# A hybrid encoder layer on eight cores: the last convolution tile's order, and the first tile's statistics three steps earlier

## What was changed

In the last tile of wave 1 two convolution groups follow each of the first four gate projections, and the last four gate projections come behind them. The convolution's store is issued ahead of the first half of the gates' store, and in the last tile between the two halves. The statistics of tile 0 move from steps 6 and 7 to 3 and 4, and the layer norm's chunks begin at step 6 in place of 9. The release of the two banks, the arithmetic on the statistics and the store of the normed tile move with them.

```diff
-STAT_STEP = 6
+STAT_STEP = 3
...
-LN0_FIRST = 9
+LN0_FIRST = 6
...
+def wave1_order(j):
+
+    if j < NT - 1:
+        return [(kind, i) for i in range(8) for kind in ("cg", "cv")]
+    o = []
+    for i in range(4):
+        o.extend([("cg", i), ("cv", 2 * i), ("cv", 2 * i + 1)])
+    return o + [("cg", i) for i in range(4, 8)]
...
@@ SyncE
+                if j > 0:
+                    store_hc(j - 1)
                 e.wait_ge(cgate_done, 8 * j + 4)
                 e.dma_start(out=cg_d[j, :, 0:4, :], in_=cgs[:, 0:4, :]).then_inc(cg_out[0], 16)
-                if j > 0:
-                    store_hc(j - 1)
+                if j == NT - 1:
+                    store_hc(j)
                 e.wait_ge(cgate_done, 8 * j + 8)
                 e.dma_start(out=cg_d[j, :, 4:8, :], in_=cgs[:, 4:8, :]).then_inc(cg_out[1], 16)
                 load_hx(j + 2)
-            store_hc(NT - 1)
...
@@ TensorE
-                for oc in range(8):
-                    project(("cg", j, oc), weights(10 + oc // 2), 128 * (oc % 2), hT[j % 2], 0, 512)
-                    if oc == 0:
-                        e.wait_ge(hx_in[j % 2], 16 * (j // 2 + 1))
-                        e.wait_ge(tb_done, 4 * j + 4)
-                    conv_group(j, oc)
+                for kind, i in wave1_order(j):
+                    if kind == "cg":
+                        project(("cg", j, i), weights(10 + i // 2), 128 * (i % 2), hT[j % 2], 0, 512)
+                    else:
+                        if i == 0:
+                            e.wait_ge(hx_in[j % 2], 16 * (j // 2 + 1))
+                            e.wait_ge(tb_done, 4 * j + 4)
+                        conv_group(j, i)
...
@@ VectorE
-                for oc in range(8):
-                    conv_gate(j, oc)
-                    conv_out(j, oc)
-                conv_back(j)
+                for kind, i in wave1_order(j):
+                    if kind == "cg":
+                        conv_gate(j, i)
+                    else:
+                        conv_out(j, i)
+                        if i == 7:
+                            conv_back(j)
```

More of the change, by code:

```diff
@@ L143, in tensor_order @@
     for j in range(NT):
-        for oc in range(8):
-            o.extend([("cg", j, oc), ("cv", j, oc)])
+        o.extend([(kind, j, i) for kind, i in wave1_order(j)])
     for t in range(64 + AHEAD):
```

## What the kernel has to compute

```python
def conformer_conv(u_val, u_glu, w_dw, b_dw, ln_g, ln_b, w_pw):
    h = u_val * jax.nn.sigmoid(u_glu)
    h = depthwise_conv(h, w_dw, width=31) + b_dw
    h = jax.nn.silu(layer_norm(h, ln_g, ln_b))
    return h @ w_pw

def mixer_layer(x, ...):
    z = rms_norm(x, norm_g) @ w_in
    c_val, c_glu, c_gate, q, k, v, a_gate = split(z)
    q, k = apply_rope(q, pos), apply_rope(k, pos)
    conv_out = conformer_conv(c_val, c_glu, ...) * jax.nn.silu(c_gate)
    attn_out = banded_sink_attention(q, k, v, sink) * jax.nn.silu(a_gate)
    return x + concatenate([conv_out, attn_out]) @ w_out
# then a final rms_norm; D = 2048, 1024 convolution channels, 8 heads of 128, window 128
```

## Where the time went without the edit

| | |
|---|---|
| median of 3 runs | 2082.76 us |
| profiled execution | 2082.02 us |
| its span, slowest core | 2080.1 us (cores 2072.7 to 2080.1) |
| TensorE busy | 2014.6 us, 97% |
| VectorE busy | 1273.8 us, 61% |
| ScalarE busy | 984.0 us, 47% |
| TensorE's mean granted clock | 0.995 to 0.997 of full on the eight cores |

### One profiled run, no edit

The page is one execution under the profiler, slowest core; times in us unless marked ns, Lnnn a source line. Parts: engine busy times, 40 slices in busy tenths (PEclk is TensorE's granted clock), DMA queues, the critical chain, the costliest instruction groups (busy, mean ns, idle before and its releaser), DMA issues.

```text
span 2080.1 us, 33991 instructions; the slowest of 8 cores (2072.7 to 2080.1 us)
## 1 busy us (share of the span) xinstructions
PE 2014.6 (97%) x11168; PEld 1002.7 (48%) x11168; DVE 1273.8 (61%) x1798; ACT 984.0 (47%) x1856; POOL 143.9 (7%) x231
## 2 busy tenths in 40 slices
PE   4999999999999999998999999999899999999998
PEld 3554555455454555544444455555444444444443
DVE  4445545555544565567888878878664675566563
ACT  4332333333211111138998888888853454345331
POOL 1100000000051132000000000000000000000000
PEclk9999999999999999999999999999999999999999
DMA  9873333333296987750215121123844434533333
GB/s 227 197 198 121 98 128 118 105 115 126 81 179 172 242 212 197 184 178 15 83 52 147 37 86 53 60 72 94 183 175 159 182 143 162 183 145 153 148 129 135
DMA packets 63496, 284.54 MB, mean 137 GB/s; under 512 B 6240, under 2 KB 27744, under 8 KB 39136
## 3 DMA queue, kind: packets, MB, share of 16 engines
q1 hardware_dynamic: 57568, 244.62, 33.7%
q0 software_dynamic: 5760, 37.75, 10.8%
HBM read 230.18 MB, written 89.92 MB: 154 GB/s over the span
## 4 chain that ended last, share of the span: by engine, by line
PE 93%; DVE 3%; DMA 2%; issue 1%; ACT 1%; DVEq 0%; SPq 0%; POOLq 0%; ACTq 0%; POOL 0%
PE bank L849 54%; PE bank L950 21%; PE bank L937 5%; PE bank L858 3%; PE bank L896 2%; PE bank L904 2%; PE bank L886 2%; DMA ws<-wsl 1%; PE bank L841 1%; PE bank L877 1%; PE bank L876 1%; DVE mx L1316 1%; PE bank L924 1%; PE bank L925 1%; DMA hx_d<-S 1%
## 5 line engine op out<-in xcount | busy, mean ns | idle before, releaser
L849 PE MATMUL bank<-hT,ws 128*128 128x512 bf16 x5376 | 1202.9, 380 | 14.2 <-DVE ag L1295 7.8
L849 PEld LDWEIGHTS bank<-hT,ws 128*128 128x128 bf16 x5376 | 521.6, 98 | 623.4 <-issue 25.4
L1047 ACT ACTIVATE th<-bank 128x512 f32<-128x512 f32 x200 | 116.2, 581 | 589.2 <-PE bank L849 577.3
L950 PE MATMUL bank<-ws,mixC 128*128 128x512 bf16 x1024 | 241.9, 379 | 0.5 <-DVE mixC L1398 0.5
L950 PE MATMUL bank<-ws,mixM 128*128 128x512 bf16 x1024 | 241.9, 379 | 0.0
L1114 ACT ACTIVATE junk<-r 128x512 bf16<-128x512 f32 x128 | 79.9, 624 | 284.5 <-DVE r L1409 257.2
L1235 DVE SCALAR_TENSOR_TENSOR hst<-th,bank 128x512 bf16<-128x512 f32 x64 | 44.0, 688 | 255.4 <-ACT th L1047 255.4
L1409 DVE TENSOR_TENSOR r<-r,bank 128x512 f32<-128x512 f32 x128 | 86.9, 683 | 128.8 <-PE bank L950 127.9
L950 PEld LDWEIGHTS bank<-ws,mixC 128*128 128x128 bf16 x1024 | 100.1, 98 | 121.5 <-issue 1.0
L950 PEld LDWEIGHTS bank<-ws,mixM 128*128 128x128 bf16 x1024 | 100.2, 98 | 120.8
L1058 ACT ACTIVATE P<-sc,nm 128x385 bf16<-128x385 f32 x256 | 154.7, 609 | 4.1 <-DVE nm L1318 2.5
(11 more groups left out here) (107 smaller groups left out, 1858.2 us busy)
## 6 DMA issues: line engine op xcount, KB each, us to landing
xin<-xs SPq DMA_DIRECT2D x32, 1024.0 KB, 6.6
ws<-wsl POOLq DMA_DIRECT2D x32, 1024.0 KB, 13.7
hT<-ht_d SPq DMA_DIRECT2D x16, 2048.0 KB, 15.3
r<-xs SPq DMA_DIRECT2D x32, 1024.0 KB, 4.9
y<-r SPq DMA_DIRECT2D x32, 1024.0 KB, 3.8
ht_d<-hT SPq DMA_DIRECT2D x8, 2048.0 KB, 7.6
hx_d<-S SPq DMA_DIRECT2D x64, 136.0 KB, 3.1
hx<-hx_d SPq DMA_DIRECT2D x8, 1088.0 KB, 8.9
```

The lines of the kernel that those rows point to most:

```text
L849: ins = e.matmul(pb[:, 0:n], lhsT=w3[:, k, col:col + 128], rhs=src[:, k, t0:t0 + n], start=(k == 0), stop=(k == 15))
L950: ins = e.matmul(pb[:, :], lhsT=(mixC, mixM)[kh][j % 2][:, k, blk * 128:blk * 128 + 128], rhs=w8[:, k, :], start=(kh == 0 and k == 0), sto ...
L1047: e.activation(out=t[:, 0:n], in_=banks[bank_of[key]][:, c0:c0 + n], func=AF.Tanh, scale=0.5).then_inc(done, 1)
```

## A guess before measuring

TensorE was taken to bound the kernel (97% busy), so only its waits could be won: 7 us less 2.2 us of new waits, about 4.8 us, giving 2078.0 us, with a range of 2073.0 to 2083.5 us.

## Timing with the edit

Change in run time: +0.26%.

The change made the kernel slower. The median went from 2082.76 us to 2088.38 us (9 runs of each). The ratio is 1.0026, with a 95% interval of 1.0017 to 1.0035. Medians take in all executions of a kernel, ratios only the fast ones, whose medians are 2082.65 and 2088.19 us here and, for the four experiments in their order, 2082.96, 2088.85, 2084.22 and 2081.28 us, against 2083.07 us for the kernel before beside them. The profiled execution's slowest core went from a span of 2080.1 us to 2086.2 us.

What follows compares the result with a forecast made beforehand.

Steps and rivals of the forecast that it cites:

- transposes from 880 ... loaded 900 to 902: Last convolution tile: transposes from 880, done 887.4, stored 893 to 895, reloaded 900 to 902, squared 902.5 us.
- The gain: TensorE waits around the attention ramp and layer norm of tile 0: about 7 us removed by the earlier statistics.
- the ramp of the attention wave: TensorE from 913 to 976 us: 10.7 us of idling before, about 3.5 us expected to stay.
- the layer norm's stretch: The 137 us behind the ramp, with tile 0's layer norm: merely moved, keeping its 4.5 us of TensorE idling.
- the second pair of squares, which must follow the q swap: Squares for tile 0's earlier statistics: TensorE waits 1.2 us for them, a cost against the gain.
- The other side: Tile 6's store takes 19.7 us, the last 12.7; reload lands about 914, TensorE stands some 11; about 2087 us; slower: 0.07.

Runs made afterwards that it cites:

- the four experiments: Whole change without earlier statistics/layer norm: 2083.01 us; kernel before with only those: 2089.48; whole change, tile 6's store ahead of loads: 2084.35; whole change, own transpose buffer: 2081.67.

## Review

### Why the prediction was wrong

The prediction was 2078.0 us (2073.0 to 2083.5), and 2088.38 us was measured.

**The main cause.** The statistics of tile 0 were moved ahead of their data. TensorE, which works in program order, reached the first statistics matmul at 906.1 us on the slowest core and stood there for 10.63 us until the tile had been reloaded and squared; on the eight cores this wait was 6.2 to 12.2 us. With the statistics and the layer norm moved alone, and the old order of the convolution, the kernel took 2089.48 us against 2083.34 us for the kernel before beside it, with the same wait of 7.6 to 12.6 us. With the new order alone it took 2083.01 us. So the loss is the move of the statistics, and the reordering that was to make room for it did nothing while the transposes stood behind a store.

**The step that failed: "transposes from 880 ... loaded 900 to 902".** The last tile's transposes write to the buffer that the store of tile 6 reads, so they wait until it has landed; behind them come their own store and the reload. The forecast priced the store of tile 6 with the median landing of the eight stores, 12.7 us, and so had the data in place at 900 to 902 us, with 1 us of waiting for it. But that store is not a typical one. It is issued when the DMA engines are busy (a share of 0.90 from 856 to 889 us before the change) behind a 2 MB tile, the rope tables and the first window. On the slowest core of the kernel before it was issued at 874.65 us and let the transposes begin at 894.47 us:

```profile
874.65 0.59 SPq L653 DMA_DIRECT2D hc_d<-hcs  x1
```

That is 19.8 us, the maximum of the eight landings (19.7 us) and not their median. In the changed kernel, on its slowest core, the store was issued at 870.36 us and landed at 895.9 us, 25.5 us later. The same core had issued it 3.9 us later before, at 874.28 us, and begun the transposes at 893.48 us. There the transposes' wait grew from 3.4 to 15.8 us and ended no sooner: what the order won was turned into waiting, 12.4 us of it. Over the eight cores the transposes began at 889.7 to 894.5 us before and at 889.2 to 896.0 us after. The reload was issued at 901.0 to 908.7 us on the eight cores, where it had been issued at 901.4 to 906.7 us.

The Trainium skill, DMA: Bandwidth & Descriptors, section Queues, rings and completion order, says that on each DMA engine the descriptors of one queue are consumed in ring order. That fits: with the store issued ahead of the 1.8 MB of rope tables and first window, its time from issue to the start of the transposes fell to 12.5 to 21.6 us over the cores, from 24.2 to 26.3 us. It does not say all: behind the same 2 MB load that time was 12.5 us on one core and 21.6 us on another. The same page, Issuing engines are not separate DMA queues, has the transfers of all queues interleave on the same 16 engines; no run here moved the weight loads, so their share is open.

**The same step, told by the runs that loosen it.** With the store issued ahead of those loads, the kernel took 2084.35 us and TensorE's longest wait for squares was 1.4 to 7.3 us. With a separate buffer for the last tile, so that its transposes wait for no store, it took 2081.67 us and the wait was 1.4 to 4.3 us. The time falls with the wait, by 4.0 and 6.7 us from the whole change's. Against the kernel before, neither run is clear of noise (ratios of 1.0004 and 0.9993). What is left in the second is again the DMA: the last store, now issued at 888 us within the busy stretch, takes 13.6 us on the slowest core.

**The gain was there, and smaller than 7 us on most cores.** The prediction was that the ramp of the attention wave keeps about 3.5 us of waits and the layer norm's stretch its 4.5 us, which removes about 7 us from the 15.3 us that TensorE idled from 856 to 1113 us on the slowest core. The clean test is a core on which the reload was in time. With the separate buffer one such core (0.3 us of wait for data) idled 8.5 us in that stretch, and with the store ahead of the loads another (0.2 us) idled 8.4 us. Before the change the cores idled 11.9 to 15.3 us there, so the gain is 3.4 to 6.9 us by the core it is counted from. These two cores had spans of 2067.6 and 2068.0 us; the fastest core before had 2072.7 us. On the slowest core of the changed kernel the idle time is 18.0 us, 7.4 us without the wait of 10.63 us, but that is no clean count, since VectorE and ScalarE may have caught up while TensorE stood. The claim that the layer norm's stretch keeps its 4.5 us was wrong in the good direction: it idles 2.1 us there, though its first chunk now begins ahead of it, at 951.9 us. TensorE's waits for the attention gate behind score matmuls fell from 7.9 us in ten to 4.8 us in eight. Which of the two moves did this, the bank release or the earlier start, was not separated.

**The squares.** The wait for "the second pair of squares, which must follow the q swap" was put at 1.2 us, and that was right: it is 1.28 us on the two cores whose reload was in time. In the changed kernel it measured 0.53 us, since the four statistics matmuls ahead of it ran 0.42 us apart in place of 0.21 us (the clock after the stall, below) and so took up part of it. Another of 1.36 us came, as before the change, behind the first gate projection (at 930.03 us): the last pair of squares stands behind its tanh in ScalarE's order. The forecast does not name it.

**The other side was named and underrated.** The forecast also gave a case in which it would be wrong: "the store of tile 6 takes its 19.7 us in the busy stretch and the last one 12.7 us", so a reload at 914 us, 11 us of standing and about 2087 us. This is close to what happened (landing at 915.9 us, 10.63 us, 2088.38 us), but part of the match is luck, as the two stores took 25.5 us and 5.2 us. The profile's landing times already held the 19.7 us, and that the last transposes had waited 3.98 us for just that store said which of the eight it was.

**What does not add up fully.** From slowest core to slowest core the span grew by 6.1 us. The idle time from 856 to 1113 us gives 2.7 us of it. Ahead of 856 us, where only the order of SyncE's stores was changed, TensorE idles 34.6 us in place of 32.7 us; the six cores with complete matmul records idle 28.3 to 34.0 us there before and 28.8 to 34.6 us after, so this is spread and no effect. Behind 1113 us it idles 17.5 us in both. The rest, about 1.5 us, is longer busy time (2016.1 against 2014.6 us); the slow clock after the stall (below) can be a part of it.

### What to carry to other kernels

Work moved earlier in an in-order engine is worth only what the arrival of its data allows: follow the data back through stores, buffers and loads to the last wait, and time that wait, before counting the slots that become free. If the producer of a buffer already waits for a store, making the producer ready sooner only lengthens that wait; it takes another buffer or a sooner landing. Never price one DMA with the median of its line: look up the very transfer. Here the slowest of eight stores was the one on the critical chain, issued in the busy stretch; issuing it 3.9 us sooner behind the same loads did not land it sooner, while on some cores issuing it ahead of 1.8 MB of them halved its time.

### What the runs showed of the hardware

**The clock after a stall.** After the 10.63 us of standing, the granted clock in the stretch of 917 to 921 us was 0.54 of full speed, close to the lower level of 1.2 GHz, and the eight statistics matmuls there started 0.42 us apart in place of 0.21 us, but for the one wait between them. From 921 us on it was 1.00 again. From the first of the eight to the next projection it took 4.04 us (916.71 to 920.75 us), where a core that had waited only 0.3 us took 3.34 us (900.80 to 904.14 us): some 0.7 us on top of the stall, as the rest fell into a wait for squares that was there anyway. In the kernel before a stall of 1.94 us came on every core; behind it a projection took 5.30 us in place of 3.61 us on two of the eight, and 3.61 us on the others.

```profile
917.00:921.00 4.00, 3.47 (x10) 0.92 (x9) 1.98 (x3) 3.05 (x6) 0.00 (x0) 0.54 1.07 449
921.00:932.00 11.00, 9.64 (x45) 4.10 (x44) 2.66 (x4) 3.44 (x6) 0.00 (x0) 1.00 0.22 94
```

**One core of each pair.** In the changed kernel the cores 0, 3, 5 and 6 have spans of 2083.0 to 2086.2 us and the others 2075.8 to 2078.5 us; with the separate buffer it is cores 1, 3, 4 and 6 at 2075.6 to 2079.2 us and the others at 2067.6 to 2072.5 us. It is one of 0 and 1, one of 2 and 3, one of 4 and 5, one of 6 and 7 each time, and in the changed kernel the later ones have the longer wait for the reload (10.6 to 12.2 us against 6.2 to 9.2 us). The reload does not make the gap, though it may widen it: over the executions of the kernel before, too, the two cores of a pair end 3.1 to 9.4 us apart. The metric takes the slowest core, so that four cores end 7 to 12 us ahead of the last brings nothing. What the two cores of a pair compete for was not measured.
